# A hybrid mixer layer on eight cores: the history's values with the weights stationary, turned afterwards

## The chip, the cores and the metric

One Trainium2 chip, all 8 of its cores. Each core computes 256 of the 2048 tokens of one sequence, with no exchange between cores. The time is device microseconds of the slowest core.

## What is computed

One layer: a projection of x (2048 x 1024) into eight column groups, three mixers side by side, a gate, an output projection and a layer norm. The part that the change touches is `i`, the values of mixer A (512 columns: 4 heads of 128), which enter as `v`:

```python
h = x @ w_in + b_in
qa, fa, ia, ub, qc, kc, vc, z = split(h)
# mixer A (HGRN2): f = lb + (1-lb) sigmoid(fa), k = (1-lb) sigmoid(-fa), v = ia
# S_t = diag(f_t) S_{t-1} + k_t outer v_t,   o_t = S_t^T silu(qa_t)
...
y = (concat(o_a, o_b, o_c) * silu(z)) @ w_out + b_out
x = layer_norm(alpha * x + y)
```

The output is x after the norm, float32, for all 2048 tokens.

## The kernel before

Every core loads a window of 448 tokens: 192 tokens of history (`NEAR`) and its own 256. The history is only needed to know the state S at the first own token. It is cut into two chunks of 96 tokens (`NEAR_CHUNKS`, `NEAR_CHUNK`), the own tokens into two chunks of 128; `STARTS` and `ENDS` hold the four pieces (`TILES` = 4). A branch after the first part of the program goes to a slower path (`far_path`) where the decay over the history is too weak; it isn't taken here.

Each product of float32 matrices is made of three products of the type fp32r: high part by high part, high by low, low by high. The weights arrive as 35 units of 512 KB (`UNITS`: F, the forget logits; I, the values; CQ, B, CK and so on, the other projections; O, the output). For each unit ScalarE rounds the high part (`split_high`, L780), VectorE subtracts to get the low part (`split_low`, L1019), and TensorE multiplies (`unit`).

The order of the steps of each of the three engines is written out by hand in `STEPS` (L193 to L239), and each engine runs its steps strictly in that order; semaphores join them. Around the change the order is:

- TensorE: four F units (`forget_logits`), four I units in two halves each, with `turn 0` ahead of the very last half (`unit I 3 1`), then `unit CQ 0 0; turn 1; unit CQ 0 1; reach_turn; turn 2; unit CQ 1 0; turn 3; unit CQ 1 1; near_state; branch; unit B 0 0` and on.
- ScalarE: `... log 3; split_high 10; turn 0; exponentials 0 0; end_exp 2; split_high 11; exponentials 0 1; turn 1; end_exp 3; turn 2; split_high 12; take CQ 0; turn 3; take CQ 1 ...`
- VectorE: `... scan 3; reach 0; take_values 0; end_keys 2; take_values 1; end_sums 3; take_values 2; take_values 3; end_keys 3; reach 1; key_products 0; split_low 10 ...`

What these steps are: `forget`, `log`, `scan`, `end_sums`, `end_exp` and `end_keys` (L1119) make, head by head, the keys of the history and of the first own chunk, weighted by their decay to the chunk's end. `turn h` transposes them on TensorE (three transposes, L579) after `end_keys h`, and after ScalarE has copied the previous head's transposes out of bank 6 (`turn` on ScalarE, L869, semaphore `turn_taken`). `values` (L524) is the I unit: its first half holds the two history pieces, its second half the two own pieces; for each piece the tokens are the stationary operand and 512 weight columns move past (L534), so that the result lies with tokens on the partitions in banks 2 to 5. Four I units add up in the same banks. `take_values t` (L1121) adds the bias to piece t and writes it to `v_nat`. `near_state` (L586) multiplies the turned keys of the history by its values for the starting state, and needs `take_values 0` and `1` and all four turns.

Of the kernel before, what the change touches and what calls it, by code (L numbers as in the profile page):

```python
# [11 lines left out]
ACT = mybir.ActivationFunctionType  # L12
# [3 lines left out]
P = 128  # L16
D = 1024
SEQ = 2048
KT = D // P
A_HEADS, B_TILES, KV = 4, 2, 2  # L20
# [15 lines left out]
OWN = SEQ // CORES  # L36
NEAR = 192
# [5 lines left out]
NEAR_CHUNKS = 2  # L43
NEAR_CHUNK = NEAR // NEAR_CHUNKS
STARTS = [c * NEAR_CHUNK for c in range(NEAR_CHUNKS)] + [NEAR + c * CHUNK for c in range(OWN // CHUNK)]
ENDS = STARTS[1:] + [WIN]
TILES = len(STARTS)
# [12 lines left out]
AT = {u: n for n, u in enumerate(UNITS)}  # L60
# [25 lines left out]
WARM_UP = 8  # L86
# [97 lines left out]
def far_valid(core):  # L184
# [8 lines left out]
STEPS = {  # L193
    "pe": """
        forget_logits 0; forget_logits 1; forget_logits 2; forget_logits 3; unit I 0 0; unit I 0 1; unit I 1 0; unit I 1 1;
        unit I 2 0; unit I 2 1; unit I 3 0; turn 0; unit I 3 1; unit CQ 0 0; turn 1; unit CQ 0 1; reach_turn; turn 2;
        unit CQ 1 0; turn 3; unit CQ 1 1; near_state; branch; unit B 0 0; unit B 0 1; unit CK 0 0; unit CK 0 1; unit Q 0 0;
        unit Q 0 1; logits 0; logits 1; unit G 0 0; unit G 0 1; unit CV 0 0; unit CV 0 1; p_turn 0; unit Q 1 0; unit Q 1 1;
        chunk_scores 0 0; v_turn; p_turn 1; chunk_scores 0 1; attend 0; unit B 1 0; attend 1; unit B 1 1; chunk_out 0 0;
# [6 lines left out]
    "act": """  # L206
        split_high 4; bound_exp; split_high 5; split_high 6; negated_in; take_forget 0; take_forget 1; take_forget 2; forget 0; forget 1; log 0;
        split_high 7; log 1; split_high 8; mean_copy; take_forget 3; forget 2; end_exp 0; split_high 9; forget 3; end_exp 1; log 2;
        log 3; split_high 10; turn 0; exponentials 0 0; end_exp 2; split_high 11; exponentials 0 1; turn 1; end_exp 3;
        turn 2; split_high 12; take CQ 0; turn 3; take CQ 1; split_high 13; near_state; branch; split_high 14; take B 0;  # L210
        exponentials 1 0; exponentials 1 1; split_high 15; take CK 0; split_high 16; take Q 0; logits 0; sigmoid 0;
        take G 0; split_high 17; sigmoid 1; logits 1; split_high 18; p_turn 0; take CV 0; split_high 19; take Q 1; v_turn;
# [37 lines left out]
def trunk_kernel(nc, xt, xr, xfar, far_ok, w, params, consts, pool_w, b_i, b_out, ln_gain, ln_bias, out):  # L250
    with ExitStack() as ctx:
        def sb(name, shape, dt=F32):
            return ctx.enter_context(nc.sbuf_tensor(name, shape, dt))

        names = """x_hi x_lo w_hi w_lo unit_done proj_taken warm_ready first_hi first_lo f_logits f_taken
            f_plus_one f_sigmoid floored f_log end_known end_exp end_ready turned turn_taken
            reach_max reach_turned reach_known values_taken near_done near_ready
            d_ready sig_ready chain_used mixed_ready mix_high mix_ready diff_ready exp_ready prep_done
            scores_done score_step scores_taken chunk_done o_taken state_ready squares_split mean_done mean_taken inv_ready norm_done
            v_turned v_taken logits_done max_ready p_exp p_ready p_turned pt_taken attend_done attend_taken  # L260
# [3 lines left out]
        sem = {name: ctx.enter_context(nc.semaphore(name)) for name in names}  # L264
# [3 lines left out]
        banks = [ctx.enter_context(nc.psum_tensor(f"bank{n}", [P, 512], F32)) for n in range(8)]  # L268
# [6 lines left out]
        xt_hi, xt_lo = (x[:, 0:KT * WIN].rearrange("p (k t) -> p k t", k=KT) for x in (xt_hi_all, xt_lo_all))  # L275
# [3 lines left out]
        landing = sb("landing", [P, KT * FAR_BLOCK])  # L279
        mixed = landing[:, 0:KT * OWN].rearrange("p (m t) -> p m t", m=KT)  # L280
        gates = landing[:, KT * OWN:2 * KT * OWN].rearrange("p (m t) -> p m t", m=KT)

        warm = sb("warm", [P, 512], mybir.dt.bfloat16)
        par = sb("par", [P, PR_N])
# [8 lines left out]
        ident = kc[:, K_ID:K_ID + P]  # L293
# [78 lines left out]
        def w_parts(n):  # L372

            if UNITS[n][0] == "O" and UNITS[n][1] >= 4:
                at = slice((UNITS[n][1] - 4) * 1024, (UNITS[n][1] - 4) * 1024 + 1024)
                return [x[:, at] for x in (xt_hi_all, xt_lo_all)]
            return w_hi[n % SLOTS][:], w_lo[n % SLOTS][:]
# [82 lines left out]
        def _(pe):  # L460
# [63 lines left out]
            def values(u, half):  # L524


                n, p = AT[u], u[1]
                hi, lo = w_parts(n)
                pe.wait_ge(sem["w_lo"], n)
                for t in range(TILES // 2 * half, TILES // 2 * (half + 1)):  # L530
                    for j in range(2):
                        toks = slice(STARTS[t], ENDS[t])
                        for step, (xx, wx) in enumerate(((xt_hi, hi), (xt_lo, hi), (xt_hi, lo))):
                            mm = nc.tensor.matmul(banks[2 + t][0:ENDS[t] - STARTS[t], :], xx[:, 2 * p + j, toks], wx[:, j * 512:j * 512 + 512],  # L534
                                                  start=(p == 0 and j == 0 and step == 0), stop=(p == 3 and j == 1 and step == 2))
                if half == 1:
                    mm.then_inc(sem["unit_done"], 1)

            def out_products(n, r, cols=slice(0, 512)):

# [26 lines left out]
            def unit(kind, i, half):  # L567
                {"I": values, "O": project_out}.get(kind, project)((kind, i), half)
# [138 lines left out]
            def far_path():  # L707
# [3 lines left out]
                for fb in range(FAR_BLOCKS):  # L711
                    for h in range(A_HEADS):
# [23 lines left out]
                        mm.then_inc(sem["far_turned"], 1)  # L736
                pe.wait_ge(sem["far_leave"], 3)

            steps = {"forget_logits": forget_logits, "unit": unit, "turn": turn, "reach_turn": reach_turn, "near_state": near_state,
                     "v_turn": v_turn, "logits": logits, "p_turn": p_turn, "attend": attend, "pool_mix": pool_mix,  # L740
                     "chunk_scores": chunk_scores, "chunk_out": chunk_out, "norm": norm}

            pe.wait_ge(sem["warm_ready"], 1)
            for _ in range(WARM_UP):
                nc.tensor.matmul(banks[2][:], warm[:, 0:P], warm[:], start=True, stop=True)
            at_branch = ORDER["pe"].index(("branch",))
            to_near = pe.mark_branch_hint_location()
            for name, *at in ORDER["pe"][:at_branch]:
# [16 lines left out]
        def _(act):  # L765
# [101 lines left out]
            def turn(h):  # L867
                act.wait_ge(sem["turned"], h + 1)
                nc.scalar.activation(kn[:, h, :], banks[6][:, 0:(NEAR_CHUNKS + 1) * P], ACT.Copy).then_inc(sem["turn_taken"], 1)  # L869

            def near_state():
                act.wait_ge(sem["near_done"], 1)
                nc.scalar.activation(state[:].rearrange("p h v -> p (h v)"), banks[7][:], ACT.Copy).then_inc(sem["near_ready"], 1)
# [105 lines left out]
            def spread(r):  # L979
# [4 lines left out]
                nc.scalar.activation(rstd[:, r:r + 1], rstd[:, r:r + 1], ACT.Exp, scale=-0.5).then_inc(sem["rstd_ready"], 1)  # L984

            steps = {"split_high": split_high, "take": take, "take_forget": take_forget, "forget": forget, "log": log_forget,
                     "end_exp": end_exp, "turn": turn, "near_state": near_state, "v_turn": v_turn,
                     "logits": logits, "p_turn": p_turn, "attend": attend, "pool_mix": pool_mix, "sigmoid": sigmoid,
                     "exponentials": exponentials, "chunk_out": chunk_out, "norm": norm, "mix": mix, "spread": spread,
                     "bound_exp": bound_exp, "mean_copy": mean_copy, "negated_in": negated_in}  # L990
# [14 lines left out]
        def _(dve):  # L1005
# [18 lines left out]
            for i, (kind, p, cols) in enumerate(FIRST):  # L1024
# [4 lines left out]
                if kind == "w":  # L1029
                    dst, src, hi = w_lo[p][:, cols], raw[p], w_hi[p][:, cols]  # L1030
                else:
                    kt = 2 * p + cols.start // WIN
                    dst, src, hi = xt_lo[:, kt, :], landing[:, p * 2 * WIN:(p + 1) * 2 * WIN], xt_hi[:, kt, :]
# [85 lines left out]
                nc.vector.tensor_tensor(e[:], e[:], k[:, h, 0:KEND], ALU.mult).then_inc(sem["end_ready"], 1)  # L1119

            def take_values(t):  # L1121
                dve.wait_ge(sem["unit_done"], AT["I", 3] + 1)
                dve.wait_ge(sem["b_i_in"], 16)
                rows_ = slice(0, ENDS[t] - STARTS[t])
                nc.vector.tensor_tensor(v_nat[rows_, t, :], banks[2 + t][rows_, :], v_bias[rows_, :], ALU.add).then_inc(sem["values_taken"], 1)
# [261 lines left out]
            def finish(r):  # L1387
# [10 lines left out]
                for n, cols in enumerate(parts):  # L1398
# [4 lines left out]

            steps = {"split_low": split_low, "take_forget": take_forget, "forget": forget, "scan": scan, "reach": reach_flag,
                     "end_sums": end_sums, "end_keys": end_keys, "take_values": take_values, "windows": windows,
                     "logits": logits, "normalise": normalise, "differences": differences, "key_products": key_products,
                     "query_products": query_products, "start_sigmoid": start_sigmoid, "use_sigmoid": use_sigmoid,
# [67 lines left out]
```

## Time and profile before

| | |
|---|---|
| time, 3 runs | 155.87, 156.82, 156.92 us; median 156.82 |
| profiled execution | 156.55 us, of which the span of the slowest core (core 0) is 154.8 us |
| spans of the eight cores | 152.6 to 154.8 us |
| TensorE / VectorE / ScalarE busy on core 0 | 93% / 79% / 68% of the span |
| mean granted TensorE clock | 0.978 to 0.993 of 2.4 GHz |

The profile is one execution, taken on the slowest core. "Busy" of a matmul is its life from start to a modelled end, and neighbours overlap, so the price of a matmul in a stream is the distance from its start to the next one's. The chain of work that ended last is found backwards from the last instruction, at each step to whatever released it.

### The profile page before, as it was taken

Reading aid. Unit: us, or ns where it says so; the run is one execution under the profiler, and the core shown is the slowest. Engines: PE = TensorE matmul, PEld = TensorE weight load, DVE = VectorE, ACT = ScalarE, POOL = GpSimd, SP = SyncE. Lnnn points to the kernel's source line nnn. Section 1 sums busy time; section 2 is a strip of 40 time slices with the busy share of each in tenths; the row PEclk is TensorE's granted clock in tenths of the full one; section 3 lists DMA queues with packets and bytes.
Section 4 is the critical chain, followed back from the end, with each engine's and each line's share of the span. In section 5 each row is a group of like instructions: output and inputs, shape, how many; then the busy total and the mean of one; then the engine's idle time right before and its main releaser. Section 6 shows DMA issues by size and latency. Waiting matters only on the chain.

```text
span 154.8 us, 2673 instructions; the slowest of 8 cores (152.6 to 154.8 us)
## 1 busy us (share of the span) xinstructions
PE 143.3 (93%) x941; PEld 128.7 (83%) x941; DVE 123.0 (79%) x297; ACT 105.7 (68%) x250; POOL 0.7 (0%) x5
## 2 busy tenths in 40 slices
PE   6869899999998999999999999999999999999930
PEld 2659699777776889999999999999999998788920
DVE  2264873325999999798988699989999799999983
ACT  4266650699999975678988369789999899620110
POOL 1000000000000000000000000000000000000000
PEclk9999999999999999999999999999999999999995
DMA  3899996950253004884335530303473989700033
GB/s 125 196 283 311 323 333 176 316 180 0 95 180 136 4 0 120 258 312 134 141 109 171 150 118 18 136 21 119 136 212 93 338 240 385 231 4 0 0 138 136
DMA packets 8258, 24.67 MB, mean 159 GB/s; under 512 B 1328, under 2 KB 2096, under 8 KB 8240
## 3 DMA queue, kind: packets, MB, share of 16 engines
q1 hardware_dynamic: 8240, 24.45, 49.5%
q8 instruction: 8, 0.13, 0.4%
q14 instruction: 10, 0.08, 0.2%
HBM read 23.40 MB, written 1.05 MB: 158 GB/s over the span
## 4 chain that ended last, share of the span: by engine, by line
PE 59%; DVE 14%; DMA 14%; ACT 5%; issue 3%; SPq 2%; DVEq 1%
PE bank L519 32%; PE bank L545 14%; DMA raw<-w 14%; PE bank L672 3%; DVE w_lo L1019 3%; DVE decay L1081 3%; SPq L393 2%; PE bank L668 2%; DVE b L1079 2%; PE bank L592 1%; PE bank L698 1%; PE bank L697 1%; DVE end_w L1119 1%; ACT decay L837 1%; ACT decay L847 1%
## 5 line engine op out<-in xcount | busy, mean ns | idle before, releaser
L519 PE MATMUL bank<-xt_hi,w_hi 128*128 128x256 f32 (+2 forms) x144 | 42.6, 296 | 0.0
L1019 DVE TENSOR_TENSOR w_lo<-raw,w_hi 128x1024 fp32r<-128x1024 f32 x28 | 33.9, 1219 | 10.4 <-ACT w_hi L780 10.1
L519 PE MATMUL bank<-xt_hi,w_lo 128*128 128x256 f32 (+2 forms) x144 | 41.2, 286 | 0.0
L519 PE MATMUL bank<-xt_lo,w_hi 128*128 128x256 f32 (+2 forms) x144 | 41.2, 286 | 0.0
L780 ACT ACTIVATE w_hi<-raw 128x1024 fp32r<-128x1024 f32 x28 | 29.5, 1053 | 17.1 <-DMA raw<-w 12.1
L519 PEld LDWEIGHTS bank<-xt_hi,w_hi 128*128 128x128 f32 x144 | 27.4, 191 | 0.5 <-issue 0.3
L519 PEld LDWEIGHTS bank<-xt_lo,w_hi 128*128 128x128 f32 x144 | 27.4, 191 | 0.1
L519 PEld LDWEIGHTS bank<-xt_hi,w_lo 128*128 128x128 f32 x144 | 27.4, 190 | 0.0
L534 PE MATMUL bank<-w_hi,xt_hi 128*96 128x512 f32 (+1 forms) x32 | 12.7, 395 | 0.0
L534 PE MATMUL bank<-w_lo,xt_hi 128*96 128x512 f32 (+1 forms) x32 | 12.6, 392 | 0.0
L534 PE MATMUL bank<-w_hi,xt_lo 128*96 128x512 f32 (+1 forms) x32 | 12.5, 390 | 0.0
L472 PE MATMUL bank<-xt_hi,w_hi 128*128 128x448 f32 x32 | 10.2, 379 | 2.4 <-ACT xt_hi L789 1.8
L472 PE MATMUL bank<-xt_lo,w_hi 128*128 128x448 f32 x32 | 9.8, 367 | 0.0
L472 PE MATMUL bank<-xt_hi,w_lo 128*128 128x448 f32 x32 | 9.8, 366 | 0.0
L472 PEld LDWEIGHTS bank<-xt_hi,w_hi 128*128 128x128 f32 x32 | 6.0, 192 | 4.1 <-ACT xt_hi L789 2.7
L982 ACT ACTIVATE rstd<-mv,eps 128x1 f32<-128x1 f32 x2 | 0.6, 295 | 12.1 <-DVE mv L1385 12.1
L1035 DVE TENSOR_TENSOR w_lo<-raw,w_hi 128x512 fp32r<-128x512 f32 (+1 forms) x5 | 2.9, 583 | 6.0 <-ACT w_hi L789 6.0
L545 PE MATMUL bank<-xt_lo,mix_hi 128*128 128x256 f32 (+1 forms) x24 | 7.6, 318 | 0.0
L545 PE MATMUL bank<-xt_hi,mix_lo 128*128 128x256 f32 (+1 forms) x24 | 7.6, 318 | 0.0
L545 PE MATMUL bank<-xt_hi,mix_hi 128*128 128x256 f32 (+1 forms) x24 | 7.6, 318 | 0.0
L534 PEld LDWEIGHTS bank<-w_lo,xt_hi 128*96 128x96 f32 (+1 forms) x32 | 5.6, 174 | 1.8
L534 PEld LDWEIGHTS bank<-w_hi,xt_lo 128*96 128x96 f32 (+1 forms) x32 | 5.6, 175 | 1.7
(162 smaller groups left out, 309.3 us busy)
## 6 DMA issues: line engine op xcount, KB each, us to landing
raw<-w SPq DMA_DIRECT2D x32, 512.0 KB, 4.6
prep<-xr SPq DMA_DIRECT2D x2, 512.0 KB, 7.9
out<-prep SPq DMA_DIRECT2D x4, 256.0 KB, 2.5
landing<-xt SPq DMA_DIRECT2D x4, 224.0 KB, 6.1
landing<-xt SPq DMA_DIRECT2D x2, 448.0 KB, 10.0
raw<-w SPq DMA_DIRECT2D x3, 256.0 KB, 5.9
kc<-consts SPq DMA_DIRECT2D x1, 755.0 KB, 11.4
decay<-b_out SPq DMA_DIRECT2D x1, 512.0 KB, 7.8
```

What stands on the lines that cost most here:

```text
L393: sp.dma_start(dst[:, cols], src[p, :, cols]).then_inc(first_in[i], 16)
L472: return nc.tensor.matmul(banks[f_banks[h]][:, 0:WIN], wx[:, c], xx[:, 2 * p + j, :], start=(p == 0 and j == 0 and step == 0), stop=(p == ...
L519: mm = nc.tensor.matmul(o, wx[:, c], xx[:, kt, toks], start=(kt == 0 and step == 0), stop=(kt == KT - 1 and step == 2))
L534: mm = nc.tensor.matmul(banks[2 + t][0:ENDS[t] - STARTS[t], :], xx[:, 2 * p + j, toks], wx[:, j * 512:j * 512 + 512], start=(p == 0 and j ...
L545: mm = nc.tensor.matmul(banks[2 + 2 * half + r + cols.start // 256][:, 0:cols.stop - cols.start], mx[:, 2 * p + j, r * P:r * P + P], wx[:, ...
L668: nc.tensor.matmul(sc[:, 0:P + 64], hb["k8"][:, t], hb["q8"][:, c, 0:P + 64], start=True, stop=True)
L672: mm = nc.tensor.matmul(sc[:, P + 64 * n:P + 64 * n + 64], level[:, t], upper, start=True, stop=True)
L780: nc.scalar.activation(w_parts(n)[0], raw[n % RAWS][:], ACT.Copy).then_inc(sem["w_hi"], 1)
L1019: nc.vector.tensor_tensor(lo, raw[n % RAWS][:], hi.bitcast(F32), ALU.subtract).then_inc(sem["w_lo"], 1)
L1035: nc.vector.tensor_tensor(dst, src[:, cols], hi.bitcast(F32), ALU.subtract).then_inc(done, 1)
L1079: nc.vector.tensor_tensor_scan(b16[:, h, :], kc[:, K_R16:K_R16 + OWN], decay[:, h, own], 0.0, ALU.mult, ALU.add).then_inc(sem["dve_step"], ...
L1081: nc.vector.tensor_tensor_scan(decay[:, h, :], kc[:, K_R128:K_R128 + WIN], decay[:, h, :], 0.0, ALU.mult, ALU.add).then_inc(sem["dve_step" ...
```

## The change

For the history (the first half of each I unit) the roles of the operands are swapped: the weights of one head (128 x 128) become stationary and the 192 history tokens move past, for 4 heads, 2 k-tiles and 3 parts: 24 matmuls of 192 columns a unit where 12 of 512 columns stood. The result lies with the value columns on the partitions: heads 0 and 1 in bank 2, heads 2 and 3 in bank 3. After the last such half a new step of ScalarE, `near_copy`, copies both banks to SBUF (`near_v`, in the half of `landing` that holds the gates later) in two instructions of 128 x 384 elements. A new step of TensorE, `near_turn`, turns them back with 8 transposes into banks 2 and 3. `take_values 0` and `1` wait for these transposes instead of for the end of I 3. The own tokens' half is as before, as is its place in the order. The accumulation groups of two heads share a bank, so none of them carries `start`; the last two of the eight warm-up matmuls open the two banks in its place.

```diff
-        unit I 2 0; unit I 2 1; unit I 3 0; turn 0; unit I 3 1; unit CQ 0 0; turn 1; unit CQ 0 1; reach_turn; turn 2;
+        unit I 2 0; unit I 2 1; unit I 3 0; turn 0; unit I 3 1; unit CQ 0 0; near_turn; turn 1; unit CQ 0 1; reach_turn; turn 2;
...
-        log 3; split_high 10; turn 0; exponentials 0 0; end_exp 2; split_high 11; exponentials 0 1; turn 1; end_exp 3;
+        log 3; split_high 10; near_copy; turn 0; exponentials 0 0; end_exp 2; split_high 11; exponentials 0 1; turn 1; end_exp 3;
...
+        near_v = landing[:, KT * OWN:KT * OWN + A_HEADS * NEAR].rearrange("p (h t) -> p h t", h=A_HEADS)
...
-                for t in range(TILES // 2 * half, TILES // 2 * (half + 1)):
+                if half == 0:
+                    for h in range(A_HEADS):
+                        for j in range(2):
+                            c = slice(j * 512 + h * P, j * 512 + h * P + P)
+                            for step, (wx, xx) in enumerate(((hi, xt_hi), (hi, xt_lo), (lo, xt_hi))):
+                                mm = nc.tensor.matmul(banks[2 + h // 2][:, h % 2 * NEAR:h % 2 * NEAR + NEAR], wx[:, c], xx[:, 2 * p + j, 0:NEAR],
+                                                      start=False, stop=(p == 3 and h % 2 == 1 and j == 1 and step == 2))
+                    if p == 3:
+                        mm.then_inc(sem["near_values"], 1)
+                    return
+                for t in range(NEAR_CHUNKS, TILES):
...
+            def near_turn():
+                for c in range(NEAR_CHUNKS):
+                    for h in range(A_HEADS):
+                        if c == 0 and h in (0, 2):
+                            pe.wait_ge(sem["near_copied"], 1 + h // 2)
+                        mm = nc.tensor.transpose(banks[2 + c][0:NEAR_CHUNK, h * P:h * P + P], near_v[:, h, STARTS[c]:ENDS[c]], ident)
+                    mm.then_inc(sem["near_turned"], 1)
...
-            for _ in range(WARM_UP):
-                nc.tensor.matmul(banks[2][:], warm[:, 0:P], warm[:], start=True, stop=True)
+            for i in range(WARM_UP):
+                opens = i >= WARM_UP - 2
+                nc.tensor.matmul(banks[2 + i % 2][:], warm[:, 0:P], warm[:], start=True, stop=not opens)
...
+            def near_copy():
+                for i in range(2):
+                    act.wait_ge(sem["near_values"], 1)
+                    nc.scalar.activation(near_v[:, 2 * i:2 * i + 2, :], banks[2 + i][:, 0:2 * NEAR].rearrange("p (h t) -> p h t", h=2),
+                                         ACT.Copy).then_inc(sem["near_copied"], 1)
...
             def take_values(t):
-                dve.wait_ge(sem["unit_done"], AT["I", 3] + 1)
+                if t < NEAR_CHUNKS:
+                    dve.wait_ge(sem["near_turned"], t + 1)
+                else:
+                    dve.wait_ge(sem["unit_done"], AT["I", 3] + 1)
```

## Rows read from the trace of the kernel before

**Rows 1.** Spans and granted clock of three of the cores.
```profile
core 0: 154.8 us, clock 0.990
...
core 4: 154.1 us, clock 0.978
...
core 7: 154.5 us, clock 0.986
```

**Rows 2.** Chain that ended last, core 0: start us, us, what.
```profile
55.97 0.41 DVE end_w L1119
...
60.18 9.36 PE bank L519 x72
...
88.61 2.88 PE bank L519 x24
...
148.23 0.02 issue
```

**Rows 3.** Timeline of TensorE, core 0: start us, us, instruction [idle before].
```profile
38.33 0.39 PE L534 MATMUL bank<-w_hi,xt_hi 128*96 128x512 f32 x1
...
41.11 0.39 PE L534 MATMUL bank<-w_hi,xt_hi 128*128 128x512 f32 x1
...
46.37 0.40 PE L534 MATMUL bank<-w_lo,xt_hi 128*96 128x512 f32 x1
47.31 0.53 PE L579 MATMUL bank<-kc,end_w 128*96 128x128 f32 x3 [0.54 <-DVE end_w L1119]
...
51.88 0.49 PE L579 MATMUL bank<-kc,end_w 128*96 128x128 f32 x3
52.13 0.36 PE L519 MATMUL bank<-xt_hi,w_hi 128*128 128x256 f32 x1
...
53.64 0.27 PE L584 MATMUL bank<-kc,reach 128*1 128x128 f32 x1
54.33 0.50 PE L579 MATMUL bank<-kc,end_w 128*96 128x128 f32 x3 [0.42 <-ACT kn L869]
...
55.98 0.28 PE L519 MATMUL bank<-xt_hi,w_lo 128*128 128x256 f32 x1
56.43 0.53 PE L579 MATMUL bank<-kc,end_w 128*96 128x128 f32 x3 [0.16 <-DVE end_w L1119]
```

**Rows 4.** Timeline of VectorE, core 0.
```profile
46.77 0.48 DVE L1119 TENSOR_TENSOR end_w<-end_w,k 128x320 f32<-128x320 f32 x1
...
52.59 0.69 DVE L1125 TENSOR_TENSOR v_nat<-bank,v_bias 96x512 f32<-96x512 f32 x1
...
55.89 0.48 DVE L1119 TENSOR_TENSOR end_w<-end_w,k 128x320 f32<-128x320 f32 x1
...
57.60 4.61 DVE L1019 TENSOR_TENSOR w_lo<-raw,w_hi 128x1024 fp32r<-128x1024 f32 x4
```

**Rows 5.** Timeline of ScalarE, core 0.
```profile
48.30 1.05 ACT L780 ACTIVATE w_hi<-raw 128x1024 fp32r<-128x1024 f32 x1
49.25 0.47 ACT L869 ACTIVATE kn<-bank 128x384 f32<-128x384 f32 x1
49.62 0.41 ACT L914 ACTIVATE prep<-prep 128x256 f32<-128x256 f32 x1
...
53.71 0.47 ACT L869 ACTIVATE kn<-bank 128x384 f32<-128x384 f32 x1
...
58.43 0.48 ACT L829 ACTIVATE qt<-bank,par 128x256 f32<-128x256 f32 x1 [0.87 <-PE bank L519]
```

**Rows 6.** Timeline of TensorE, core 0, around the first chunk scores (float32, two passes each).
```profile
80.46 0.49 PE L668 MATMUL bank<-prep 128*128 128x192 f32 x2
80.79 0.78 PE L672 MATMUL bank<-prep 128*128 128x64 f32 x6
81.41 0.60 PE L602 MATMUL bank<-kc,vt_ 128*128 128x128 f32 x4
```

**Rows 7.** Timeline of TensorE, core 4, at its first turn.
```profile
47.43 0.49 PE L579 MATMUL bank<-kc,end_w 128*96 128x128 f32 x3
```

More of the change, by code:

```diff
@@ L256, in trunk_kernel @@
             f_plus_one f_sigmoid floored f_log end_known end_exp end_ready turned turn_taken
-            reach_max reach_turned reach_known values_taken near_done near_ready
+            near_values near_copied near_turned reach_max reach_turned reach_known values_taken near_done near_ready
             d_ready sig_ready chain_used mixed_ready mix_high mix_ready diff_ready exp_ready prep_done
@@ L535, in values @@
                                                   start=(p == 0 and j == 0 and step == 0), stop=(p == 3 and j == 1 and step == 2))
-                if half == 1:
-                    mm.then_inc(sem["unit_done"], 1)
+                mm.then_inc(sem["unit_done"], 1)
+            def near_turn():
[5 more added lines that the diff above has]
+                    mm.then_inc(sem["near_turned"], 1)
             def out_products(n, r, cols=slice(0, 512)):
@@ L737, in far_path @@
                 pe.wait_ge(sem["far_leave"], 3)
-            steps = {"forget_logits": forget_logits, "unit": unit, "turn": turn, "reach_turn": reach_turn, "near_state": near_state,
+            steps = {"forget_logits": forget_logits, "unit": unit, "turn": turn, "near_turn": near_turn, "reach_turn": reach_turn, "near_state": near_state,
                      "v_turn": v_turn, "logits": logits, "p_turn": p_turn, "attend": attend, "pool_mix": pool_mix,
@@ L986, in _ @@
             steps = {"split_high": split_high, "take": take, "take_forget": take_forget, "forget": forget, "log": log_forget,
-                     "end_exp": end_exp, "turn": turn, "near_state": near_state, "v_turn": v_turn,
+                     "end_exp": end_exp, "turn": turn, "near_copy": near_copy, "near_state": near_state, "v_turn": v_turn,
                      "logits": logits, "p_turn": p_turn, "attend": attend, "pool_mix": pool_mix, "sigmoid": sigmoid,
```

## The prediction

> **What bounds the kernel now.** I read the spans of the cores first: core 0 is the slowest with 154.8 us, core 7 is 0.3 us behind it and core 4 0.7 us [rows 1]; the execution took 156.55 us, so 1.75 us lie around the span. Then the chain of work that ended last on core 0. From 56.43 us to 148.23 us it consists of 70 pieces of TensorE without a single other engine; ahead of that it ends in VectorE's `end_keys 3` at 55.97 [rows 2, 3]. So whatever moves the time at which TensorE comes to the big run of projections behind `near_state` moves the end one for one, and TensorE's time inside the I units only counts if TensorE is what others wait for there. Third, therefore, the three timelines between 38 and 60 us.
>
> TensorE is not last at its first turn. The last matmul of `unit I 3 0` starts at 46.37; at 0.23 us from start to start the turn could start at 46.60, and it starts at 47.31, when `end_keys 0` (start 46.77, 0.48 us) is done [rows 3, 4]. That is 0.71 us of slack. VectorE and ScalarE are busy nearly without a gap there, with scans and exponentials that wait for no I unit.
>
> TensorE waits twice more. It could start `turn 2` 0.11 us after `reach_turn` at 53.64, so at 53.75, and starts at 54.33, when ScalarE's copy of the previous turn (start 53.71, 0.47 us) is out of bank 6: slack 0.58. It could start `turn 3` 0.12 us after the matmul at 55.98, so at 56.10, and starts at 56.43, behind `end_keys 3` (55.89 and 0.48): slack 0.33 [rows 3 to 5]. Behind that nothing of core 0's chain is anyone else's.
>
> **The halves of the I units.** Removed: per unit 12 matmuls of 512 columns. Twelve of them run from 38.33 to 41.11, 2.78 us, so 48 cost 11.1 us [rows 3]. Added: 96 matmuls of 192 columns, fp32r, each with 128 x 128 new weights. The trace has no fp32r matmul under 256 columns. From below: float32 passes of only 64 columns, whose weights have the same shape, still take 0.62 us for six (80.79 to 81.41), 0.103 us each, so a weight load does not go faster than that [rows 6]. From above, in the same mode: 24 projections of 256 columns take 2.88 us, 0.120 us each [rows 2]. I take 0.107, near the lower end, as 192 columns leave the load and not the columns as the limit: 96 x 0.107 = 10.3 us, 0.8 us less than before. The ends are 9.9 us (1.2 less) and 11.5 us (0.4 more). So a quarter of the columns goes, and hardly any time: the 512-column matmuls hid their weight loads and the 192-column ones do not.
>
> The rule of the Trainium skill, page "TensorE: Matmul & The Clock Gate", section "LDWEIGHTS (loading the stationary operand)", is P/1.2 ns for P weight columns, 107 ns for 128; the 0.103 us of [rows 6] agrees with it within 5%. The same page's section "Back-to-back issue gap" has N/2.4 + 2.5 ns for an isolated stream, which for N = 192 is 82.5 ns; by that the 96 matmuls would take 7.9 us instead of 10.3.
>
> On core 0 none of these prices reaches the end. All of them leave TensorE at `turn 0` no later than 46.60 + 0.4 = 47.0, ahead of 47.31. A gain makes its wait longer; a loss of up to 0.71 us, that is up to 0.123 us a matmul, is covered. Where that cover is gone (core 4 starts its first turn at 47.43 straight behind the matmuls [rows 7]), the change of the halves counts in full, -0.8 us by my value and +0.4 at the upper end.
>
> **near_copy.** Two ScalarE copies of 128 x 384 from PSUM. The same shape is `turn`'s copy: 49.25 to the next start at 49.62, 0.37 us each [rows 5]. Together 0.74 us, put between `split_high 10` (48.30) and `turn 0` (49.25), where ScalarE works without a gap until past 53.71. Behind them in ScalarE's queue are all of its steps; the one that TensorE waits for is the copy of `turn 1` at 53.71, which becomes 54.45. So `turn 2` on TensorE moves from 54.33 to 55.07. `end_exp 2` and `3` move too: `end_exp 3` started at 54.56 behind VectorE's `end_sums 3`, and now starts at 54.82 behind the copy, which leaves `end_keys 3` at 55.89 where it is. ScalarE's shift itself ends at 58.43, where it had been idle for 0.87 us [rows 5].
>
> **near_turn.** Eight transposes with 96 x 128 results. Three of that kind take 51.88 to 52.13, 0.083 us each; four of 128 x 128 take 0.11 each (0.44 us). 8 x 0.10 = 0.8 us, between 0.67 and 0.88. They start at 51.88 where `turn 1` did; `near_copied` was given by 49.25 + 0.84 = 50.1, so there is no wait for it. TensorE comes to `turn 2` at 53.75 + 0.8 = 54.55, still ahead of the 55.07 that ScalarE's copy sets: hidden behind the 0.58 us of slack and ScalarE's own shift. If ScalarE were not there, it would cost 0.8 - 0.58 = 0.2 us at `turn 2`.
>
> **take_values.** The first four transposes are done at about 51.88 + 4 x 0.1 + 0.2 = 52.5 and `take_values 0` started at 52.59 [rows 4]: no wait on core 0, and VectorE's line through `end_keys 3` to `split_low 10` at 57.60 stays. On a core whose VectorE was ahead, `take_values 0` now waits, and behind it `end_keys 2`, the other `take_values`, `end_keys 3`, the flag, and the next four `split_low`. From `take_values 0` to the end of `end_keys 3` it is 55.89 + 0.48 - 52.59 = 3.8 us, and TensorE, which must first do `near_turn`'s second half, `turn 1`, two halves of CQ 0 and one of CQ 1, needs 4.3 us from there (51.88 to 56.10, plus 0.1): TensorE arrives last or equal. Swapped banks of the warm-up, `start` flags and the place of `near_v` cost nothing: their matmuls and bytes are the same in number, and the gates are written later than 60 us.
>
> **Sum on core 0.** I units 0 (kept back by `end_keys 0`); `turn 2` + 0.74 from ScalarE; `turn 3` could then start at 56.10 + 0.74 = 56.84 instead of 56.43: **+0.41 us**. `near_state` and everything behind it follows, B 0 near 60.4; its low part, `split_low 10`, is done at about 58.8 and hides nothing less. Core 7 looks like core 0, 154.5 + 0.4 = 154.9; core 4 gets -0.8 + 0.8 = 0, or +1.2 at the upper price, 155.3. The slowest core is again at 155.2, so the execution at 156.55 + 0.4 = 157.0. It is 0.27 us under the median of the three runs, and on the median's scale the forecast is 156.8 + 0.4 = **157.2 us**. Bounds of this case, with the spread of the runs (155.9 to 156.9): 155.9 to 158.3.
>
> **Rivals.**
>
> *Narrow fp32r matmuls run at the float32 rate (slower).* No row shows fp32r under 256 columns. If the mode only pays from some width between 192 and 256 on, each product would cost what a float32 product of 192 columns costs: two passes, 80.46 to 80.79, 0.33 us [rows 6]. Then 96 x 0.33 = 31.7 us, 20.6 more than before. The three slacks go (0.71 + 0.58 + 0.33, so -1.6) and `near_turn` costs its 0.8: +19.8, about **176.6 us**. It decides from 0.123 us a matmul on. For it: the kernel uses fp32r nowhere below 256, and the float32 passes show that operand type sets the rate. Against: from 256 to 512 columns the price of fp32r (0.120 and 0.23) follows the columns, and nothing in the weight load's rows hints at another mode for a shorter stream. Chance 0.18.
>
> *One float32 pass (slower).* The same, but at 0.165 us: 15.8 us, 4.7 more; less 1.6, plus 0.8: +3.9, **160.7 us**. Chance 0.06.
>
> *The columns are what counts (faster).* At 0.0825 us the halves give back 3.1 us, less `near_turn`'s 0.8: 2.3, **154.5 us**. That is the page's gap formula as a mechanism: weight loads hidden behind short matmuls. But the float32 rows of 64 columns stop at 0.103, and TensorE would wait for `end_keys 0`; the gain would need VectorE's line of work to come earlier too. With both hurdles: chance 0.08.
>
> *No effect beyond the measurement* is the forecast itself: cost 0.4 us, chance 0.63. The rest, 0.05, is a wait that I have not seen, such as ScalarE's shift reaching a `split_low`; 1 to 3 us.
>
> **Numbers.** A measurement of this kernel tells about 1% (1.6 us) from no change. Faster 0.08; same 0.65; slower 0.27 (0.18 + 0.06 + 0.03). The range must leave out no more than 2 in 10, so it takes in the faster case and the one-pass case and leaves out the float32 rate: 154.5 to 161.0. The likeliest case's own is 155.9 to 158.3.
>
> **What would show it.** In the profile after: the 192-column matmuls 0.10 to 0.12 us from start to start; if 0.16 or 0.33, a rival holds. On core 0, `turn 0` still at 47.3 with a longer wait for `end_w`; ScalarE's copy of `turn 1` at 54.4 and `turn 2` right behind it at 55.1; `take_values 0` at 52.6; `near_state`'s start moved from 58.2 to 58.6. Wrong would be: `turn 0` released by TensorE's own matmuls, `take_values 0` behind 53 us on core 0, or a wait of TensorE after 60 us.

## The result and the profile after

The changed kernel takes 157.48 us (median of 38 runs) against 156.35 us for the kernel before in the same jobs. Some executions of any kernel here run some 10% longer in a slower state; the ratio and the mean spans below leave them out, the two medians do not. The ratio is 1.0062, 95% interval 1.0043 to 1.0080, so 0.6% or 1.0 us slower (0.7 to 1.25 us). The forecast was 0.4 us slower, within 1%, in a range of 154.5 to 161.0 us.

The spans of the cores, beside [rows 1]:

```profile
core 0: 154.1 us, clock 0.985
core 1: 154.1 us, clock 0.990
core 2: 154.5 us, clock 0.986
...
core 7: 154.5 us, clock 0.981
```

The clock is what it was. In the trace of before some cores came late to their turns; here none does. Core 0's TensorE in the first I unit and at the turns (the timeline, as in [rows 3]):

```profile
27.38 0.25 PE L537 MATMUL bank<-xt_hi,w_hi 128*128 128x192 f32 x1
27.47 0.28 PE L537 MATMUL bank<-xt_lo,w_hi 128*128 128x192 f32 x1
27.58 0.27 PE L537 MATMUL bank<-xt_hi,w_lo 128*128 128x192 f32 x1
...
30.04 0.42 PE L546 MATMUL bank<-w_hi,xt_hi 128*128 128x512 f32 x1
...
46.19 0.27 PE L537 MATMUL bank<-xt_hi,w_lo 128*128 128x192 f32 x1
46.30 0.49 PE L598 MATMUL bank<-kc,end_w 128*96 128x128 f32 x3
50.81 1.03 PE L555 MATMUL bank<-kc,landing 128*96 128x128 f32 x8
51.69 0.49 PE L598 MATMUL bank<-kc,end_w 128*96 128x128 f32 x3
53.44 0.27 PE L603 MATMUL bank<-kc,reach 128*1 128x128 f32 x1
53.55 0.49 PE L598 MATMUL bank<-kc,end_w 128*96 128x128 f32 x3
55.30 0.53 PE L598 MATMUL bank<-kc,end_w 128*96 128x128 f32 x3
57.09 1.95 PE L611 MATMUL bank<-v_nat,kn 96*128 96x128 f32 x16
```

Three things are to be seen. The 24 matmuls of 192 columns take 27.38 to 30.04, 0.111 us each. There is no bracket behind any of the turns: TensorE does not wait for `end_keys` or for the copy of the previous turn, where it waited three times in [rows 3]. And the eight transposes stand in full in its line, 50.81 to 51.69, 0.88 us.

The chain that ended last says the same (core 7, start us, us, what): from 17.17 on it runs in TensorE through the F and I units, where before it went through VectorE and ScalarE until 56.

```profile
17.17 10.15 PE bank L473 x48
27.32 2.66 PE bank L537 x24
29.98 2.77 PE bank L546 x12
32.75 2.66 PE bank L537 x24
```

The new wait is on VectorE, `take_values 0` for the transposes (timeline of core 0; on the eight cores it is 0.63 to 2.08 us):

```profile
51.45 0.69 DVE L1154 TENSOR_TENSOR v_nat<-bank,v_bias 96x512 f32<-96x512 f32 x1 [1.59 <-PE bank L555]
```

**A measure that is finer than the time.** The time is that of the slowest of eight cores and scatters by 0.3% and more; in the trace of before alone the first I matmul starts between 27.00 and 28.16 us, core by core. So each trace was also read by its line of TensorE, on the cores that wait nowhere: from the first I matmul to the start of `near_state` (the first stretch), and from there to the last output matmul (the second). On core 0 above the first is 57.09 - 27.38 = 29.71 us, and it is 29.70 to 29.72 on all eight cores. In the trace of before, core 2 has 56.23 - 27.04 = 29.19, as have all four other cores without a wait; cores 0, 3 and 7 waited and have 30.91, 29.66 and 30.09. The second stretch is 89.7 us on every core of both kernels. What is left of a span behind it, the norm and the storing of the output, is 6.9 us on the mean over the cores in the trace of before and 7.2 us in that of the changed kernel. The line is thus longer by 0.52 us. Beside it stands the mean of the eight spans over the runs of a job, less that of the kernel before in the same job; its standard error is 0.1 to 0.15 us, 0.3 for `e10_fewer_instr` and `e11_half_turns`. The table gives the first stretch of the cores that wait nowhere.

| run | ratio (95% interval) | mean span, us against before | first stretch, us | second stretch, us |
|---|---|---|---|---|
| changed kernel | 1.0062 (1.0043 to 1.0080) | not recorded for its job | 29.71 | 89.7 |
| e7_before_again | 0.9990 (0.9962 to 1.0018) | -0.06 | 29.19 | 89.7 |
| e1_no_turn | 1.0018 (0.9979 to 1.0057) | 0.00 | 28.81 | 89.7 |
| e2_no_copy | 1.0030 (0.9998 to 1.0062) | +0.49 | 29.71 | 89.7; core 7: 89.96 |
| e3_halves_alone | 1.0000 (0.9969 to 1.0030) | -0.23 | 28.81 | 89.7; core 3: 90.19 |
| e4_steps_alone | 1.0029 (1.0000 to 1.0059) | +0.80 | 30.09 | 89.7; cores 3 and 6: 90.35, 90.29 |
| e6_copy_alone | 0.9983 (0.9948 to 1.0018) | +0.10 | 29.19 | 89.7 |
| v1_order | 0.9974 (0.9939 to 1.0010) | +0.01 | 29.22 | 89.7 |
| e5_widths | none (one run counts) | +1.09 | 30.00 | 89.7 |
| e8_more_turns | 1.0500 (1.0446 to 1.0555) | +7.70 | 32.30 | 92.4 to 96.1 |
| e9_turns_behind | 1.0239 (1.0187 to 1.0291) | +3.28 | 29.72 | 92.35 |
| e10_fewer_instr | 1.0568 (1.0521 to 1.0615) | +7.55 | 32.47 | 92.8 to 96.4 |
| e11_half_turns | 1.0511 (1.0432 to 1.0591) | +6.40 | 31.00 | 91.2 to 96.4 |

### The profile page after: what moved, and what is told of

Its sections match the earlier page's. It is cut to its first block, busy times and chain, and to the rows that moved or that the text cites. A ratio compares the mean times of both kernels' runs of the same rounds, so it can differ in the third digit from the quotient of the medians.

```text
span 154.1 us, 2787 instructions; the slowest of 8 cores (153.7 to 154.5 us)
## 1 busy us (share of the span) xinstructions
PE 143.2 (93%) x997; PEld 132.6 (86%) x997; DVE 122.9 (80%) x297; ACT 106.8 (69%) x252; POOL 0.7 (0%) x5
## 3 DMA queue, kind: packets, MB, share of 16 engines
HBM read 23.40 MB, written 1.05 MB: 159 GB/s over the span
## 4 chain that ended last, share of the span: by engine, by line
PE 84%; DMA 6%; DVE 3%; SPq 2%; issue 1%; ACT 1%; DVEq 0%
PE bank L520 35%; PE bank L564 14%; PE bank L546 7%; PE bank L537 7%; PE bank L473 6%; DMA raw<-w 6%; PE bank L691 3%; SPq L394 2%; PE bank L687 2%; PE bank L611 1%; PE bank L717 1%; PE bank L716 1%; PE bank L598 1%; DVE w_lo L1045 1%; PE bank L634 1%
## 5 line engine op out<-in xcount | busy, mean ns | idle before, releaser
L520 PEld LDWEIGHTS bank<-xt_lo,w_hi 128*128 128x128 f32 x144 | 27.4, 191 | 0.1
L537 PE MATMUL bank<-xt_hi,w_lo 128*128 128x192 f32 x32 | 8.8, 274 | 0.0
L537 PE MATMUL bank<-xt_lo,w_hi 128*128 128x192 f32 x32 | 8.8, 274 | 0.0
L537 PE MATMUL bank<-xt_hi,w_hi 128*128 128x192 f32 x32 | 8.7, 271 | 0.0
L841 ACT ACTIVATE lin<-bank,par 128x256 f32<-128x256 f32 x12 | 5.5, 462 | 1.3 <-PE bank L520 1.2
L473 PEld LDWEIGHTS bank<-xt_lo,w_hi 128*128 128x128 f32 x32 | 6.0, 188 | 0.5
```

What stands on the lines that cost most here:

```text
L473: return nc.tensor.matmul(banks[f_banks[h]][:, 0:WIN], wx[:, c], xx[:, 2 * p + j, :], start=(p == 0 and j == 0 and step == 0), stop=(p == ...
L520: mm = nc.tensor.matmul(o, wx[:, c], xx[:, kt, toks], start=(kt == 0 and step == 0), stop=(kt == KT - 1 and step == 2))
L537: mm = nc.tensor.matmul(banks[2 + h // 2][:, h % 2 * NEAR:h % 2 * NEAR + NEAR], wx[:, c], xx[:, 2 * p + j, 0:NEAR], start=False, stop=(p = ...
L841: nc.scalar.activation(lin[c % 2][:], src, ACT.Identity, bias=bias(u))
```

## The experiments

Two theories stood at the start. Theory 1: TensorE's own line sets the end, the halves give 0.35 us back (first I matmul to `turn 0`: 18.92 us after, 19.27 us before on core 4) and the transposes take 0.87. Theory 2 is the prediction's: ScalarE's copy holds back `turn 2`, and what the halves give is lost in a wait.

**Which part costs: four kernels.** The first leaves the transposes out, so that the history's values stay unturned.

```diff
-unit CQ 0 0; near_turn; turn 1;
+unit CQ 0 0; turn 1;
...
-                    dve.wait_ge(sem["near_turned"], t + 1)
+                    dve.wait_ge(sem["near_copied"], 2)
```

> The changed kernel without its eight transposes: the copy stays, and take_values 0 and 1 wait for the copy; the history's values are then wrong, which leaves out their turning. Theory 1 (TensorE's own line of work is what the cores wait for; the halves give 0.35 us back, the transposes cost 0.87): 0.35 us under the kernel before, -0.2%. Theory 2 (ScalarE's copy, which holds back turn 2, as the prediction had it): still 0.4 us over it, +0.3%. From the first I matmul to near_state on a core without waits: 28.8 us by theory 1 (29.19 before, 29.70 after).

The second leaves the copy out:

```diff
-split_high 10; near_copy; turn 0;
+split_high 10; turn 0;
...
-                        if c == 0 and h in (0, 2):
-                            pe.wait_ge(sem["near_copied"], 1 + h // 2)
```

> The changed kernel without ScalarE's two copies: the eight transposes stay and turn whatever lies in near_v, so the history's values are left out. Theory 1: as the changed kernel, +0.5 us or more over the kernel before (the changed one measured +0.6%, about 1.0 us). Theory 2: the cost is gone, within 0.1 us of the kernel before. From the first I matmul to near_state: 29.7 us by theory 1 on every core.

The third leaves out both, with `take_values` waiting for the last of the 192-column matmuls:

```diff
-split_high 10; near_copy; turn 0;
+split_high 10; turn 0;
...
-unit CQ 0 0; near_turn; turn 1;
+unit CQ 0 0; turn 1;
...
-                    dve.wait_ge(sem["near_turned"], t + 1)
+                    dve.wait_ge(sem["near_values"], 1)
```

> Only the halves of the I units are changed; neither copy nor transposes (the turning of the history's values is left out). Theory 1: 0.35 us under the kernel before, -0.2%, 28.8 us from the first I matmul to near_state. Theory 2: no change (0.0 us), as a gain ahead of turn 0 is lost in the wait for end_keys 0.

The fourth has the old halves and both new steps:

```diff
-                if half == 0:
...
-                for t in range(NEAR_CHUNKS, TILES):
+                for t in range(TILES // 2 * half, TILES // 2 * (half + 1)):
...
-nc.tensor.transpose(banks[2 + c][0:NEAR_CHUNK, h * P
+nc.tensor.transpose(banks[7][0:NEAR_CHUNK, h * P
```

> The old halves (tokens stationary, 512 columns), with the copy and the eight transposes put in as extra work, turned into bank 7 and thrown away; take_values 0 and 1 wait for them as in the changed kernel. Theory 1: the transposes' 0.87 us in full, +0.6% over the kernel before, and 30.06 us from the first I matmul to near_state. Theory 2: +0.4 us, +0.3%, set by the copy.

On the cores that wait nowhere the first stretch gave theory 1's number in all four, to 0.03 us: 28.81, 29.71, 28.81, 30.09. The ratios are too coarse to tell +0.3% from +0.5%, but the mean spans follow: +0.49 with the transposes and no copy, -0.23 with neither, +0.80 with the old halves and both steps. Without the copy the cost stays, so theory 2 has the wrong part. One number is off theory 1: without the transposes but with the copy it should be -0.38 and is 0.00; against the third kernel's -0.23 that is 0.23 us with an error of 0.16, too little to say by itself that the copy costs there. The first kernel's trace says more: `turn 2` starts late on four of eight cores, by 1.17 us on core 4 (there behind ScalarE's copy of the turn before, as the profile has it) and by 0.2 to 0.3 us on cores 1 to 3, and the mean of its eight first stretches is 29.19, the same as before. In the third kernel's trace the gain is in full on cores 4 to 7 (28.80 to 28.82) and lost in part or whole on cores 0 to 3, which wait at their turns (29.65 to 32.79). So a gain in TensorE's line ahead of the turns only reaches the time on the cores that do not wait.

**The copy alone, and the kernel before once more.** The old halves with the copy, thrown away, for which `take_values 0` and `1` wait too:

```diff
-log 3; split_high 10; turn 0;
+log 3; split_high 10; near_copy; turn 0;
```

> The old halves with ScalarE's two copies put in ahead of turn 0 as extra work, no transposes; take_values 0 and 1 wait for the copies too. Theory 1: no change, 29.19 us on cores that wait nowhere. Theory 2 (the copy holds back turn 2): +0.4 us, and 0.4 us more from the first I matmul to near_state on the late cores.

> The kernel before once more, for what its cores look like in another execution. Both theories: ratio 1.00; cores that wait nowhere again 29.19 us from the first I matmul to near_state, late cores more. From the last matmul's start to the end 6.9 us on the mean over the cores if the shorter end in the trace of before belongs to that kernel, 7.2 to 7.4 if it is only that execution.

The copy alone costs nothing that can be measured in the time (0.9983, mean span +0.10, error 0.09). In the trace `turn 2` is late on three cores (0, 2 and 6: first stretches of 29.43, 29.26 and 30.06). Core 6, timeline of TensorE:

```profile
46.90 0.49 PE L590 MATMUL bank<-kc,end_w 128*96 128x128 f32 x3
51.43 0.49 PE L590 MATMUL bank<-kc,end_w 128*96 128x128 f32 x3
54.15 0.50 PE L590 MATMUL bank<-kc,end_w 128*96 128x128 f32 x3 [0.69 <-ACT kn L881]
55.91 0.49 PE L590 MATMUL bank<-kc,end_w 128*96 128x128 f32 x3
```

On this core `turn 2` waits 0.69 us for the copy of the turn before it, the wait that was forecast for core 0. How much of it the added copies cause is not shown, as such waits stand in kernels without them too: 0.42 us on core 0 of before [rows 3], 0.30 to 0.43 on three cores of the third kernel. In the changed kernel no core has it: all eight are at 29.70 to 29.72, with the transposes in TensorE's line ahead of `turn 2`. The kernel before in its second trace has 29.18 to 29.20 on all eight cores: no core waited, where three had in the first. The core on which the prediction's sum was made was late in that execution; the chain of its trace runs through a load of weights until 28.41 us.

**The waits of late cores.** The steps that those waits are for, in another order:

```diff
-split_high 11; exponentials 0 1; turn 1; end_exp 3;
+split_high 11; turn 1; exponentials 0 1; end_exp 3;
...
-differences 0; split_low 9; end_keys 0; forget 3;
+differences 0; end_keys 0; split_low 9; forget 3;
...
-reach 0; take_values 0; end_keys 2; take_values 1; end_sums 3; take_values 2; take_values 3; end_keys 3;
+reach 0; end_sums 3; end_keys 2; take_values 0; take_values 1; take_values 2; end_keys 3; take_values 3;
```

> The kernel before with another order of the steps that late cores wait for: on VectorE end_keys 0 ahead of split_low 9, end_sums 3 ahead of end_keys 2, take_values 3 behind end_keys 3; on ScalarE turn 1 ahead of exponentials 0 1. If late cores set the time: their waits at turn 0, 2 and 3 (1.6 us on core 0 of the trace of before) shrink to under 0.5 us, and the time falls by 0.3 to 0.8 us. If TensorE's line alone sets it: 29.19 us as before and no change of the time within 0.2%.

Ratio 0.9974 with 1 inside the interval, mean span +0.01. All eight cores of the trace have 29.21 to 29.23, none late, so the order was not tried on the case it was made for. It is no gain that can be shown.

**The price of a narrow matmul.** This kernel leaves 64 history tokens out in I 1 and 128 in I 2, and adds 64 columns too many in I 3, so its values are wrong and only the price is read:

```diff
+                    wide = (NEAR, 128, 64, 256)[p]
...
-banks[2 + h // 2][:, h % 2 * NEAR:h % 2 * NEAR + NEAR], wx[:, c], xx[:, 2 * p + j, 0:NEAR],
+banks[2 + h // 2][:, h % 2 * NEAR:h % 2 * NEAR + wide], wx[:, c], xx[:, 2 * p + j, 0:wide],
```

> The changed kernel with another width in the first half of each I unit: 192 columns for I 0, 128 for I 1 (64 of the history tokens left out), 64 for I 2 (128 left out), 256 for I 3. Theory 1 (a matmul is held by its own weight load once its columns take less than that): 0.111 us from start to start at 192 and the same 0.11 at 128 and at 64, 0.120 at 256. Rival (the price follows the columns, with a fixed part): on the line through 256, 320 and 512 columns (0.120, 0.147, 0.23) 0.093 at 192, which the changed kernel has already refused, and by a line from 192 (0.111) and 256 (0.120) 0.102 at 128 and 0.093 at 64.

Timeline of TensorE, core 2, in I 1, I 2 and I 3:

```profile
34.09 0.27 PE L537 MATMUL bank<-xt_hi,w_lo 128*128 128x128 f32 x1
34.20 0.27 PE L537 MATMUL bank<-xt_hi,w_hi 128*128 128x128 f32 x1
34.31 0.27 PE L537 MATMUL bank<-xt_lo,w_hi 128*128 128x128 f32 x1
...
40.30 0.28 PE L537 MATMUL bank<-xt_hi,w_hi 128*128 128x64 f32 x1
40.41 0.28 PE L537 MATMUL bank<-xt_lo,w_hi 128*128 128x64 f32 x1
40.52 0.28 PE L537 MATMUL bank<-xt_hi,w_lo 128*128 128x64 f32 x1
...
46.11 0.28 PE L537 MATMUL bank<-xt_hi,w_lo 128*128 128x256 f32 x1
46.23 0.28 PE L537 MATMUL bank<-xt_hi,w_hi 128*128 128x256 f32 x1
46.35 0.28 PE L537 MATMUL bank<-xt_lo,w_hi 128*128 128x256 f32 x1
```

0.11 us at 128 and at 64 columns, the same as at 192 (0.111), and 0.12 at 256. From 64 to 192 columns the price doesn't move at all. So the columns do not set the price there. What is common to the three widths is the load of 128 x 128 new weights; that it takes the 0.111 us is argued and not shown, as no run changes the size of the weights in this stream. The eight transposes, whose weights are only 96 columns wide (in float32, not fp32r), take 0.109 us each, hardly less. The rule P/1.2 ns of the Trainium skill, page "TensorE: Matmul & The Clock Gate", section "LDWEIGHTS (loading the stationary operand)", gives 107 ns: the runs agree within 4%. The same page, section "Back-to-back issue gap", gives N/2.4 + 2.5 ns, 82.5 ns for 192 columns, as the gap of an isolated matmul, which under-counts at small N; this stream paid 0.111 us.

**Does a longer line cost its length?** 24 more transposes behind `near_turn`:

```diff
                     mm.then_inc(sem["near_turned"], 1)
+                for n in range(24):
+                    nc.tensor.transpose(banks[7][0:NEAR_CHUNK, n % 4 * P:n % 4 * P + P], near_v[:, n % 4, STARTS[n % 2]:ENDS[n % 2]], ident)
```

> The changed kernel with 24 more transposes behind near_turn, thrown away in bank 7; take_values wait for the first eight only. Theory 1 (each us in TensorE's line is a us at the end): 24 x 0.109 = 2.6 us more than the changed kernel, 32.3 us from the first I matmul to near_state on every core, and about +2.2% over the kernel before. Theory 2 (slack at turn 2 and turn 3 takes it in): up to 0.9 us less than that, 1.7 us more than the changed kernel.

The first stretch became 32.30 on seven cores (33.00 on core 3, which waited at `turn 0`), as theory 1 had it, and no slack took anything in; but the time rose by 5.0% instead of 2.2%, and the second stretch, never touched, grew from 89.7 to between 92.4 and 96.1 us. Core 4, TensorE around `near_state` and the branch behind it:

```profile
60.12 1.95 PE L613 MATMUL bank<-v_nat,kn 96*128 96x128 f32 x16
65.55 0.57 PE L520 MATMUL bank<-xt_hi,w_hi 128*128 128x272 f32 x1 [3.48 <-issue]
65.92 0.43 PE L520 MATMUL bank<-xt_lo,w_hi 128*128 128x272 f32 x1
```

The same two lines of the changed kernel, core 4:

```profile
57.20 1.95 PE L611 MATMUL bank<-v_nat,kn 96*128 96x128 f32 x16
58.91 0.37 PE L520 MATMUL bank<-xt_hi,w_hi 128*128 128x272 f32 x1
```

TensorE stands still for 3.48 us where the changed kernel goes on at once, and no semaphore of the profile releases it ("issue"). The instruction in which its sequencer stays is the branch itself (source line 140, core 4, shortest, median and longest in ns), with 24 more transposes ahead of it and in the changed kernel:

```profile
L140 PEldq COMPARE_BRANCH  x1: 4940/4940/4940, 60.4 to 60.4; - x1
L140 PEldq COMPARE_BRANCH  x1: 383/383/383, 57.5 to 57.5; - x1
```

Then the windows of the same core show the clock granted behind that idle time:

```profile
60.00:65.00 5.00, 2.07 (x19) 1.88 (x17) 4.47 (x8) 2.02 (x3) 0.00 (x0) 0.95 0.82 224
65.00:70.00 5.00, 4.45 (x20) 4.48 (x21) 0.00 (x0) 0.00 (x0) 0.00 (x0) 0.50 0.70 204
70.00:75.00 5.00, 5.00 (x33) 5.00 (x33) 2.37 (x5) 3.57 (x12) 0.00 (x0) 0.86 0.08 12
```

(the columns: stretch, busy TensorE, weight load, VectorE, ScalarE, GpSimd, granted clock, share and GB/s of the DMA engines.) 0.50 is the 1.2 GHz level, after 3.48 us without a matmul. A 272-column matmul then takes 0.227 us (the mean over 23) instead of 0.123, so 24 of them lose 2.5 us. The sum closes: from the start of `near_state` to the first matmul of B it is 5.43 us instead of 1.71 (3.7 more), from there to the third matmul of 320 columns 5.99 instead of 3.34 (2.65 more), and core 4's second stretch is 96.08 instead of 89.69, 6.4 more. Three kernels were to tell what makes it stand still. The same 24 behind the branch:

```diff
-near_state; branch; unit B 0 0;
+near_state; branch; extra_turns; unit B 0 0;
...
+            def extra_turns():
+                for n in range(24):
+                    nc.tensor.transpose(banks[6][0:NEAR_CHUNK, n % 4 * P:n % 4 * P + P], near_v[:, n % 4, STARTS[n % 2]:ENDS[n % 2]], ident)
```

> 24 more transposes as in the run with 24 behind near_turn, but behind the branch, into bank 6. Theory 3 (the 5 us beyond the transposes' own 2.6 come from what TensorE has to issue ahead of the branch): the wait after near_state is gone, and the time is 2.6 us over the changed kernel, +2.3% over the kernel before. Rival (TensorE's lateness itself costs the rest, by the weights that come late behind it): again about +5%.

Twelve long matmuls in place of the 24 transposes:

```diff
+                for n in range(12):
+                    nc.tensor.matmul(banks[7][:], xt_hi[:, n % KT, 0:P], w_parts(AT["CQ", 0])[0][:, 0:512], start=True, stop=True)
```

> Instead of 24 more transposes (2.6 us) 12 more fp32r matmuls of 512 columns (12 x 0.228 = 2.7 us) at the same place ahead of the branch: the same time in half the instructions. Theory 3 by number of instructions: the wait behind near_state is shorter or gone, time +2.3 to +3.5% over the kernel before. Theory 3 by time, or lateness: as with 24 transposes, +5%.

And 12 of the transposes ahead of the branch:

```diff
+                for n in range(12):
+                    nc.tensor.transpose(banks[7][0:NEAR_CHUNK, n % 4 * P:n % 4 * P + P], near_v[:, n % 4, STARTS[n % 2]:ENDS[n % 2]], ident)
```

> The changed kernel with 12 instead of 24 more transposes behind near_turn, 1.3 us: where the extra wait begins. If it grows evenly with what stands ahead of the branch: half of the 5 us, +3.0% over the kernel before. If there is a threshold that 12 do not pass: 1.3 us and no wait behind near_state, +1.5%.

Behind the branch the 24 cost 2.65 us in the second stretch on every core, 2.4% against the 2.3% expected, and no core waits at the branch (0.38 to 0.39 us in it). Ahead of it twelve are enough for the whole loss (5.1%), whether they take 1.3 us or, as matmuls, 2.7 (5.7%). So the loss does not grow evenly. Nor is it TensorE's lateness: core 0 of the third kernel, where VectorE was late too, comes to `near_state` at 60.99 us, behind all 24 cores of these three kernels, and is 0.38 us in the branch. There is a step in what stands ahead of the branch, and the changed kernel, which added 48 matmuls and 8 transposes there, is at most 12 from it. The instruction queue shows the same step. Part 3 of the page (packets, MB, share), changed kernel:

```profile
q8 instruction: 8, 0.13, 0.4%
```

and with 24 more transposes ahead of the branch:

```profile
q8 instruction: 10, 0.16, 0.4%
```

It is 10 with 12 transposes and with 12 matmuls too, on every core; 9 with 24 behind the branch; 8 in the rest, with 9 on one core of the changed kernel, on one of the second kernel and on four of the one with other widths. The traces also keep the time of each packet. With more ahead of the branch, on all 24 cores of the three kernels, TensorE is 2.6 to 5.4 us in the branch and leaves it 1.05 to 1.56 us behind the landing of one 16 KB packet of this queue; on core 4 above the packet lands at 63.84 and the branch ends at 65.39. The same part of that core's profile for the stretch from 62.5 to 63.9 us alone:

```profile
q8 instruction: 1, 0.02, 5.7%
```

In the other eleven traces it is 0.38 to 0.39 us in the branch on every core, and the next packet lands only afterwards. So TensorE waits in the branch for a block of instructions. On cores 2 to 4 with 12 transposes the profile puts the wait down to VectorE's `w_lo`, but there too the branch took 2.7 to 3.1 us. The Trainium skill, page "Runtime: NRT & Kernel Launch", section "Instruction fetch mechanics", says that a taken branch whose target isn't in the window already loaded has to wait for its page; the wait and the packets agree with that, and without the 12 the same branch finds its target. By what rule the block is there or not, no row shows. Twelve instructions fewer or a branch further ahead was not tried.

## Why the prediction was right, and where it was not

The time lay in the range and the likeliest case (within 1%, slightly slower) held. That the sum of 0.4 us came near the 1.0 measured (0.7 to 1.25) is in part luck: it took the gain of the halves and the price of the transposes for hidden and the copy for the cost, and the traces show the reverse of each.

- **Price of a 192-column matmul: held.** Forecast 0.107 between 0.103 and 0.120, measured 0.111. That the columns do not set it was shown by 64 and 128 columns at the same price; that the weight load does stays an argument. The lower bound was read a little low: in the six float32 passes of [rows 6] the first two starts are 0.055 us apart and the others 0.110 to 0.112, which is the price that came. Both slow rivals (0.165 and 0.33 us) and the fast one (0.083) fell with it.
- **What the halves give: mis-sized.** Forecast 0.8 us, measured 0.35 to `turn 0`. The 0.004 us between 0.107 and 0.111 make 0.4 us over 96 matmuls. The 24 took 2.66 us for a unit where the old twelve took 2.77, 0.11 a unit; a part of that went in a slightly longer second half (2.76 against 2.73 us).
- **"On core 0 none of these prices reaches the end": failed.** This was the step that chose what bounds the I units. The 0.71 us of slack at `turn 0` belonged to one execution of one core. In the second trace of the kernel before no core had it, in the one of the changed kernel none either, and there `turn 0` is released by TensorE's own matmuls, the first of the signs that the prediction named for being wrong. Slack of this kind is real where a core is late (four of eight cores in the third kernel's trace), but it is not the rule. The prices of the halves and of the transposes both reach the end; core 4, named in the prediction as the core whose "cover is gone", was the rule.
- **near_copy, +0.41 by `turn 2`: failed as the cause.** Taken out, the cost stayed (+0.49); put in alone, it was within the error. A late `turn 2` was seen on three cores with the copy alone and on four with the new halves and the copy, 1.17 us at the most, and on none of the changed kernel, where the transposes stand ahead of it.
- **near_turn hidden: failed.** Sized at 0.8, it took 0.87 to 0.88 (the lower bound of 0.083 us a transpose was a misreading, as the three of a turn start 0.109 us apart), and it lies open in TensorE's line. The line's sum is -0.35 + 0.87 = +0.52 (29.19 to 29.71).
- **take_values: held where it counts.** For core 0 no wait was forecast; it waits 1.59 us there, and 0.63 to 2.08 us on the others, as VectorE was late nowhere. But nobody waits for it: TensorE shows no wait behind it on any core.
- **Stays open:** 0.52 of the 1.0 us is in the line. The interval's lower end is 0.7. The second kernel, with the same line, had +0.49 in the mean span and a ratio of 1.0030 whose interval overlaps that of the changed kernel. Behind the last matmul the mean over the cores was 6.9 us in the first trace of before, 7.0 in the second and 7.2 in the changed kernel's, and single cores have 6.7 to 7.9; that may be 0.2 of it, by the transfers of one execution or not. Whether the remaining 0.2 to 0.7 us is scatter or a cost is not settled.
- **Two sums.** At 0.0825 us the 96 matmuls would give back 3.2 us and not 3.1, which puts that rival at 154.4 and not 154.5. And from what terms the upper bound of 158.3 comes, the prediction does not say; its largest cost, 1.2 us, on the slowest run of before gives 158.1. Neither changes its outcome.

## What to carry over

Making weights stationary for a shorter stream pays only down to some width, here between 192 and 256 columns; below it columns that are saved save nothing, while transposes that the swap brings are paid in full. Before a slack is used to hide a cost, look for it on the other cores and in another execution: a wait for a line of work that came late in one execution isn't there every time. And where a program branches, count what is issued ahead of the branch, as one small addition can cost several us at once; the duration of the branch instruction in the trace shows it.

## What the runs showed of the hardware

- An fp32r matmul with 128 x 128 new weights takes 0.111 us from start to start at 64, 128 and 192 columns, 0.120 at 256.
- Twelve or 24 more TensorE instructions with their weight loads ahead of a branch made it stay in the branch for 2.6 to 5.4 us (24 cores of three kernels) instead of 0.38 to 0.39, until 1.05 to 1.56 us behind the landing of a 16 KB instruction packet. Idle time between matmuls: with twelve matmuls 2.9 to 3.9 us on all eight cores, with twelve transposes 3.1 to 3.7 on five cores and 1.2 to 1.7 on three, both with 10 instead of 8 packets in the instruction queue.
- Behind 3.5 us without a matmul the granted clock was 0.50 (the 1.2 GHz level) for about 5.6 us, with a 272-column matmul at 0.227 us instead of 0.123; the pause and the slow stretch together cost core 4 6.4 us.
- Traces of the same kernel differ in which cores wait: three of eight in one execution, none in another, with the line of the others the same to 0.02 us.
